# Sums of squares of q and k by matmuls at four column positions, and one tile of z_v moved between two halves of w_ada

## The chip, the cores and the metric

The kernel runs on one core of a Trainium2 chip. The metric is the device time of one execution in microseconds (us); lower is better.

## The reference, cut to what matters

One layer of a hybrid decoder is computed in float32 for 576 tokens: 512 of a prompt and 8 new sequences of 8. `h` is the normed input, scaled and shifted by rows of `mod`, which come from `w_ada`. `h @ w_in` gives, among others, `z_v` (1024 channels) and `z_qkv` (3072 channels: 8 heads of q, k and v, 128 each). The latter go through a causal convolution of four taps and SiLU; q and k are then normed over the 128 channels of a head.

```
mod = (jax.nn.silu(c) @ w_ada + b_ada).reshape(B, N_MOD, 1, D_MODEL)
h = rmsnorm(x, norm1) * (1 + sc1) + sh1
z = h @ w_in
zu, zv, zqkv, zz, zb, za, ga, gb = jnp.split(z, np.cumsum(IN_SIZES)[:-1].tolist(), axis=-1)
qkv, conv_new = causal_conv(zqkv, conv_buf, conv_w)
q, k, v = jnp.split(jax.nn.silu(qkv), [DN_QK, 2 * DN_QK], axis=-1)
q, k = l2norm(q...), l2norm(k...)        # x * rsqrt(sum(x * x, axis=-1) + EPS), per token and head
o, s_new = gated_delta_rule(q, k, v, g, beta, s0, min(DN_CHUNK, T))
```

The change touches how `sum(x * x)` over a head's channels is made for each token, head and each of q and k (16 sums for a token), and the order of some work in front of `z_v`.

## The kernel before, in words

The program has one stream of instructions for each engine and orders them by semaphores: an engine waits until a counter has reached a number, and everything behind that wait on the same engine waits as well. Each stream is in order. There are three phases, with a barrier between them; the change lies in the first two.

**phase_front.** `h` is kept with channels on partitions (`hT`, 8 chunks of 128 channels by 576 tokens). `z_v` is made by tiles of 128 tokens by 512 columns, each a sum over the 8 chunks (`zv_half(t, h)`, line 417: chunks 0 to 3 for h = 0, 4 to 7 for h = 1, tile t into its own PSUM bank). Chunks 4 to 7 of `hT` are scaled and shifted only once the second half of the first rows of `mod` is there. That half is made by `ada_first(i, 1)` for i = 0 and 1 (line 365; 16 matmuls of 32 output rows at four column positions each), from two pieces of `w_ada` that SP loads into the tiles `aT` and `vn`. VectorE then adds the bias (line 561), `mod_transposes(1)` (line 375) turns the rows, and VectorE and ScalarE scale and shift (lines 573 and 324). On PE the order by hand is, from line 430: the upper halves of z_v's tiles 0 and 1, `ada_first(0, 1)`, `ada_first(1, 1)`, the upper half of tile 2, `mod_transposes(1)`, the upper half of tile 3, then the lower halves; `ada(4)` and on (line 382) use slots of w_ada that SP reloads.

**phase_mid.** `z_qkv` is made by 24 blocks of 128 channels (`CH`: first the 8 of k, then the 8 of q, then v). Blocks 0 and 1 are plain products; the others go in 11 pairs i, with n = 2 + 2i and n + 1, each of seven products of halves (`product(i, k)`, line 1336, Strassen-like), whose results VectorE adds up (`pair_sums`, line 1687). `between(n)` (line 1292) puts small work on PE after product 3 and `between(n + 1)` after product 6. For a block, ScalarE makes the first tap of the convolution (`first_tap`), VectorE the other three (`convolve`), ScalarE the SiLU (`apply_silu`) into `qkvT`. VectorE's program for a pair is `pair_sums(i)`: the sums, `prepare(n)` ahead of the last one (line 1715, the sum with product 6), the convolutions, `prepare(n + 1)`. `prepare` holds the work on the gates and on the decay masks, spread over the blocks: on ScalarE `difference(t)` for n = 7 to 11 and the exponentials at n = 3, 6 and 12; on VectorE `mask_decay` for n = 13 to 17 and `raw` from n = 16.

The squares of block n, for the first 16 blocks: PE transposes the block by five pieces of tokens into PSUM (`qk_transposes(n)`, line 1270, in `between(n + 2)`; it waits for the SiLU of block n and for the square of block n - 1), and ScalarE squares each piece with a running sum along the channels (`square(n)`, line 1055: five activations with an accumulator, which lands in `m.ss`). GpSimd turns the sums into the norms of k (`gates`, after the 8 k blocks) and of q (`scales`). Five constants of that program: PLAIN is 2, PAIRS 11, NT 5, SEQ 512, TOK 576.

ScalarE's order in a pair (lines 1135 to 1148; `first_tap(n)` waits for VectorE's sum with product 5, `first_tap(n + 1)` for that with product 6, and the squares stand there for n up to 16):

```
apply_silu(n - 2)
stage_p1(i)
prepare(n)
apply_silu(n - 1)
square(n - 2)
first_tap(n)
first_tap(n + 1)
prepare(n + 1)
square(n - 1)
```

Of the kernel before, what the change touches and what calls it, by code (L numbers as in the profile page):

```python
# [17 lines left out]
SEQ = 512  # L18
# [5 lines left out]
H = 8  # L24
# [9 lines left out]
def tile_cols(t):  # L34
    return slice(128 * t, 128 * t + ROWS[t])
# [126 lines left out]
def phase_front(nc, m, ins, outs, st, psum):  # L162
# [5 lines left out]
    with ExitStack() as ctx:  # L168
# [60 lines left out]
        with nc.Block() as block:  # L229
# [127 lines left out]
            def _(pe):  # L357
# [7 lines left out]
                def ada_first(i, h):  # L365

                    pe.wait_ge(hslot[h][i], 32)
                    w = (late_ada if h else early_ada)[i].rearrange("p (c n) -> p c n", c=4)
                    for c in range(4):
                        for q in range(4):  # L370
                            last = te.matmul(psum[32 * q:32 * q + 32, 7, 256 * h:256 * h + 256], cT[:, 4 * i + c, :], w[:, c, 256 * q:256 * q + 256],
                                             start=i + c == 0, stop=i == 1 and c == 3, tile_position=(0, 32 * q))
                    last.then_inc(adamm, 1)
# [40 lines left out]
                pe.wait_ge(s1, 1)  # L414
                mod_transposes(0)

                def zv_half(t, h):

                    if t == 2 and h == 0:
                        pe.wait_ge(xev, 5)  # L420
                    for c in range(4 * h, 4 * h + 4):
                        if t == 0:
                            pe.wait_ge(hod if c % 2 else hev, c // 2 + 1)
                        last = te.matmul(psum[:, zv_bank(t), :], m.hT[:, c, tile_cols(t)], zv0[:, c, :], start=c == 0, stop=c == KC - 1)  # L424
                    if h:
                        last.then_inc(vmm, 1)
# [3 lines left out]
                zv_half(0, 0)  # L430
                zv_half(1, 0)
                ada_first(0, 1)
                ada_first(1, 1)
                zv_half(2, 0)
                mod_transposes(1)
                zv_half(3, 0)
                st.wait(pe, first)
                for i, (j, t) in enumerate(ZV_ORDER):
                    if i == 4:
# [286 lines left out]
def phase_mid(nc, m, ins, outs, st, psum):  # L726
# [12 lines left out]
    with ExitStack() as ctx:  # L739
# [4 lines left out]
        def at(name, shape, offset, dt=F32, start=None):  # L744
            return nc.alloc_sbuf_tensor_at(name, shape, dt, offset=(base if start is None else start) + offset)
# [1 line left out]
        aT = at("attnT", [128, 32, 128], 16384)  # L747
        T64 = at("T64", [128, 32, 64], 32768)
        wba, baT, sel = at("w_ba", [128, KC, 32], 32768), at("baT", [128, TOK], 33792), at("ba_sum", [128, 16], 36096)
        sqb, sqn = at("qk_sq", [128, 512], 36160), at("qk_sq_new", [64, 128], 38208)  # L750
        cout = at("conv_out", [HIST * (NB + 1), 2, 512], 32768)
        S1s, S2s = (at("S1", [128, 4, 128], 28672), at("S1_late", [128, 4, 128], 32768)), (at("S2", [128, 4, 128], 30720), at("S2_late", [128, 4, 128], 38720))
        U2s, U4 = (at("U2", [128, HALF], 27520), at("U2_late", [128, HALF], 34816)), at("U4", [128, HALF], 3 * 2304 + 4832 + 4832, start=zz_base)
# [14 lines left out]
        def small(name, shape):  # L768
            size = 4 * math.prod(shape[1:])
            small_at[0] += -(-size // 32) * 32  # L770
            return at(name, shape, small_at[0] - -(-size // 32) * 32)
# [10 lines left out]
        rr, egn, bm = small("rr", [128, NT, 16]), small("egl_new", [128, 64]), small("block_of_four", [64, 4])  # L782
        gmask, gcT, dtb, alog = small("g_masked", [64, 64]), small("gcT", [40, 128]), small("dtb", [128, H]), small("alog", [128, H])
        ms, fo = small("ms", [128, 2, 4]), small("fo", [128, 2, 4])
        qkvT, hT, zzT = m.qkvT, m.hT, m.zzT
        r_of = lambda t: r if t < NEW else qkvT[:, 0:H, 128:256]
        w_of = lambda t: w if t < NEW else qkvT[:, H:2 * H, 256:384]
# [4 lines left out]
        udiag, tdiag, u4 = sem("U_diag_stored"), sem("T_diag_stored"), sem("U_new_stored")  # L792
        scr, gcb = sem("gc_scratch"), sem("gc_broadcast")
        zmm, zev, hist, taken, conv, cstep, silu = (sem(n) for n in ("z_mm", "z_ev", "hist_staged", "last_taken", "conv_done", "conv_step", "silu_done"))
        qtr, qsq, init = sem("qk_tr"), sem("qk_squared"), sem("mid_init")
        pmm, win, p1d, sd4, td = sem("qkv_pair_mm"), sem("qkv_pair_sum"), sem("p1_staged"), sem("qkv_S_done"), sem("qkv_T_done")
        tap = sem("first_tap")
        bamm, baev, basum, bad = sem("ba_mm"), sem("ba_ev"), sem("ba_sum_mm"), sem("ba_done")
# [73 lines left out]
        with nc.Block() as block:  # L872
# [66 lines left out]
            def _(pool):  # L939
                p = nc.gpsimd  # L940
                p.memset(wba[:, :, :], 0.0).then_inc(init, 1)
                p.memset(m.ss[:, :, :], 1.0).then_inc(init, 1)
                p.memset(m.ba[:, :, :], 0.0).then_inc(init, 1)
                for x in (gc, gt):
                    p.memset(x[:, :, :], 0.0).then_inc(init, 1)
# [15 lines left out]

                def gates():

                    pool.wait_ge(qsq, 8)
                    pool.wait_ge(aprep, 8)
                    sk = m.ss[:, :, H:2 * H]
                    step(p.tensor_scalar(rr[:, :, 0:H], sk, EPS, None, ALU.add))
                    half = m.half[:, 0:40].rearrange("p (t h) -> p t h", h=H)
                    step(p.tensor_tensor(xa[:, :, :], rr[:, :, 0:H], half, ALU.pow))
                    step(p.tensor_tensor(rki[:, :, :], rr[:, :, 0:H], xa[:, :, :], ALU.mult))  # L970
                    step(p.tensor_tensor(ax[:, :, :], xa[:, :, :], xa[:, :, :], ALU.mult))
                    step(p.tensor_tensor(nnbk[:, :, :], beta[:, :, :], ax[:, :, :], ALU.mult))
                    step(p.tensor_scalar(nbk[:, :, :], nnbk[:, :, :], -1.0, None, ALU.mult))
                    step(p.tensor_tensor(kdec[:, :, :], kdec[:, :, :], nnbk[:, :, :], ALU.mult))
                    p.tensor_scalar(negc[:, :, :], egc[:, :, :], -1.0, None, ALU.mult).then_inc(nbd, 1)

                def scales():

                    pool.wait_ge(qsq, 16)
                    step(p.tensor_scalar(rr[:, :, H:2 * H], m.ss[:, :, 0:H], EPS, None, ALU.add))  # L980
                    half = m.half[:, 0:40].rearrange("p (t h) -> p t h", h=H)
                    step(p.tensor_tensor(cq[:, :, :], rr[:, :, H:2 * H], half, ALU.pow))
                    step(p.tensor_scalar(cq[:, :, :], cq[:, :, :], 128 ** -0.5, None, ALU.mult))
                    step(p.tensor_tensor(cq2[:, :, :], cq[:, :, :], cq[:, :, :], ALU.mult))
                    p.tensor_scalar(cq2[:, :, :], cq2[:, :, :], 1.0 / 128, None, ALU.mult).then_inc(qd, 1)
# [51 lines left out]
            def _(act):  # L1037
# [15 lines left out]
                    a.activation(qkvT[:, CH[n], SEQ:TOK].rearrange("p (b s) -> p b s", s=NS), newy(n), ACT.Silu).then_inc(silu, 1)  # L1053

                def square(n):
                    act.wait_ge(qtr, n + 1)
                    if n:
                        act.wait_ge(qsq, n)
                    for t in range(4):
                        cs = slice(128 * t, 128 * t + 128)  # L1060
                        a.activation(sqb[:, cs], psum[:, 4, cs], ACT.Square, accum_out=m.ss[:, t, CH[n]:CH[n] + 1])
                    a.activation(sqn[:, :], psum[0:64, 5, 0:128], ACT.Square, accum_out=m.ss[0:64, 4, CH[n]:CH[n] + 1]).then_inc(qsq, 1)

                def stage_p1(i):

# [69 lines left out]
                for i in range(PAIRS):  # L1135
                    n = PLAIN + 2 * i
                    if i:
                        apply_silu(n - 2)
                    stage_p1(i)
                    prepare(n)  # L1140
                    apply_silu(n - 1)
                    if n <= 16:
# [3 lines that stand above are left out]
                    prepare(n + 1)  # L1146
                    if n <= 16:
                        square(n - 1)
                apply_silu(NCH - 2)
                apply_silu(NCH - 1)  # L1150

# [115 lines left out]
            def _(pe):  # L1267
                te = nc.tensor

                def qk_transposes(n):  # L1270
                    pe.wait_ge(silu, n + 1)
                    if n:
                        pe.wait_ge(qsq, n)
                    for t in range(NT):
                        last = te.transpose(psum[0:ROWS[t], 4 + t // 4, 128 * (t % 4):128 * (t % 4) + 128], qkvT[:, CH[n], tile_cols(t)], m.ident[:, :])
                    last.then_inc(qtr, 1)

                def raw_products(i):
                    t, g = i // 2, i % 2
# [12 lines left out]
                def between(n):  # L1292
# [20 lines left out]
                    if n == 5:  # L1313
                        pe.wait_ge(prep, 6)
                        te.transpose(psum[0:40, 6, 0:128], gc[:, :, :].rearrange("p t h -> p (t h)"), m.ident[:, :]).then_inc(gctr, 1)
                        te.matmul(psum[:, 7, 0:64], m.blk[0][0:64, :], gmask[:, :], start=True, stop=True).then_inc(egm, 1)
                    if 2 <= n < 18:
                        qk_transposes(n - 2)
                    if n == 16:
                        pe.wait_ge(dmask, 1)  # L1320
                        pe.wait_ge(gcd, 1)
                        pe.wait_ge(aprep, 9)
# [46 lines left out]
                def v_transposes(i):  # L1369
                    t, g = i // 2, i % 2  # L1370
                    if i < 8 and i >= 2:
                        pe.wait_ge(vev, i - 1)
                    if i == 0:
                        pe.wait_ge(qsq, 16)
                        pe.wait_ge(silu, NCH)
                    for h in range(4):
                        last = te.transpose(bank(4 + g)[0:ROWS[t], h, :], vT(t, 4 * g + h), m.ident[:, :])
                    last.then_inc(vtr, 1)
# [1951 lines left out]
```

## Time and profile before

| what | value |
|---|---|
| median of 3 runs | 1150.08 us (1148.43 to 1152.04) |
| the profiled execution's own time | 1149.93 us |
| its span, first to last instruction | 1148.2 us |
| mean granted TensorE clock | 0.964 of 2.4 GHz |
| PE busy | 1066.7 us (93%) |
| VectorE, ScalarE, GpSimd busy | 606.6, 237.0, 154.4 us |

In the profile PE is TensorE's matmul, PEld its weight load, DVE VectorE, ACT ScalarE, POOL GpSimd, SP the engine that issues most DMAs. A plain matmul of float32 has two records in the trace, with a weight load each; a transpose has one. A matmul's record lasts longer than its stretch in the queue, as matmuls are pipelined: the time that a group takes is read from its start to the start of what follows. "L1275" is line 1275 of the kernel before. The granted clock is a share of 2.4 GHz.

### The profile page before, as it was taken

What the parts mean: (1) busy time and instruction counts of PE and PEld (TensorE: products, weight loads), DVE (VectorE), ACT (ScalarE), POOL (GpSimd) and SP (SyncE); (2) the same over time, 40 slices, a digit from 0 to 9 for tenths busy, and PEclk for the clock granted to TensorE, in tenths of its full rate; (3) what the DMA queues carried; (4) which work ended last, traced back from release to release, by engine and by line L of the source; (5) the groups of instructions that cost most, each with busy time, mean ns of one, the idle gap of its engine ahead of it and who ended that gap; (6) DMA issues with size and microseconds to landing.
All of it is one profiled execution on the core that took longest, in us unless ns stands there. A gap on an engine that the chain in (4) does not pass through costs nothing. (4 is left out here: it accounts for less than half of the span.)

```text
span 1148.2 us, 15183 instructions
## 1 busy us (share of the span) xinstructions
PE 1066.7 (93%) x5897; PEld 702.2 (61%) x5897; DVE 606.6 (53%) x1191; ACT 237.0 (21%) x662; POOL 154.4 (13%) x305
## 2 busy tenths in 40 slices
PE   5999998999999999998999999999996999997786
PEld 3355777777777877788767777774554333332222
DVE  3123737467797668266857455454456533332327
ACT  3110010377731222266210101000111000000002
POOL 3000500011413100033110000010001111211001
PEclk9899998999999999899999999999996999998998
DMA  9986643053434325223466523247967999999976
GB/s 334 346 261 185 216 79 77 9 140 78 74 74 74 77 45 119 29 76 93 154 215 169 95 74 74 74 152 314 362 248 276 405 420 416 419 418 418 415 295 222
DMA packets 98600, 230.19 MB, mean 200 GB/s; under 512 B 21461, under 2 KB 40206, under 8 KB 86596
## 3 DMA queue, kind: packets, MB, share of 16 engines
q1 hardware_dynamic: 88744, 206.37, 54.5%
q10 hardware_dynamic: 4804, 13.27, 3.5%
q0 software_dynamic: 4976, 9.52, 2.3%
q8 instruction: 49, 0.80, 0.3%
q14 instruction: 27, 0.22, 0.1%
HBM read 210.08 MB, written 27.27 MB: 207 GB/s over the span
## 5 line engine op out<-in xcount | busy, mean ns | idle before, releaser
L2828 PE MATMUL ps<-w_gate_up,xT 128*64 128x512 f32 x528 | 126.8, 618 | 11.9 <-DMA w_gate_up<-w_e_up 11.9
L696 PE MATMUL ps<-hT,w_ring 128*128 128x288 f32 x384 | 97.3, 414 | 3.7 <-PEq L105 3.7
L2828 PEld LDWEIGHTS ps<-w_gate_up,xT 128*64 128x64 f32 x528 | 40.4, 143 | 94.7 <-issue 78.7
L696 PEld LDWEIGHTS ps<-hT,w_ring 128*128 128x128 f32 x384 | 73.7, 194 | 23.9 <-issue 4.0
L2850 PE MATMUL ps<-w_down,actT 128*64 128x512 f32 x248 | 60.1, 613 | 8.3 <-DVE actT L3027 8.3
L1346 PE MATMUL ps<-hT,w_ring 128*128 128x288 f32 x264 | 67.7, 406 | 0.0
L1631 DVE SCALAR_TENSOR_TENSOR conv_y<-z_staged,convT,conv_y 128x600 f32<-128x600 f32 x72 | 59.7, 842 | 9.1 <-ACT conv_y L1081 7.3
L1346 PEld LDWEIGHTS ps<-hT,w_ring 128*128 128x128 f32 x264 | 49.3, 190 | 13.2 <-issue 0.5
L3023 DVE TENSOR_TENSOR act<-silu_gate,ps 128x256 f32<-128x256 f32 x17 | 7.2, 421 | 92.9 <-ACT silu_gate L2806 92.9
L2806 ACT ACTIVATE silu_gate<-ps 128x256 f32<-128x256 f32 x17 | 6.5, 384 | 221.3 <-PE ps L2828 221.3
L2990 DVE SCALAR_TENSOR_TENSOR y_block<-ps,slot_of_prompt,g_prompt 128x1024 f32<-128x1024 f32 x16 | 20.5, 1284 | 43.6 <-PE ps L2850 43.6
L2768 POOL DMA_INDIRECT pair_scratch<-y_block,pairs x16 | 16.1, 1009 | 194.8 <-DVE y_block L2992 194.8
L2850 PEld LDWEIGHTS ps<-w_down,actT 128*64 128x64 f32 x248 | 17.3, 140 | 40.0 <-issue 28.7
L2310 PE MATMUL ps<-T_mixers,w_ring 128*128 128x288 f32 x128 | 33.6, 406 | 0.0
L2482 DVE TENSOR_TENSOR pair_sums<-pair_sums,ps 128x288 f32<-128x288 f32 x14 | 6.4, 454 | 50.6 <-PE ps L2310 50.6
L1081 ACT ACTIVATE conv_y<-z_staged,convT 128x600 f32<-128x600 f32 x24 | 19.1, 796 | 67.7 <-DVE z_staged L1711 58.9
L1412 PE MATMUL ps<-hT,w_ring 128*128 128x288 f32 x128 | 32.8, 411 | 0.0
L2340 PE MATMUL ps<-w_ring,mT 128*128 128x512 f32 x64 | 30.5, 627 | 2.3 <-issue 2.3
L424 PE MATMUL ps<-w_ring,hT 128*128 128x512 f32 x64 | 31.3, 645 | 1.2 <-DVE hT L573 1.2
L1412 PEld LDWEIGHTS ps<-hT,w_ring 128*128 128x128 f32 x128 | 23.7, 190 | 10.5 <-issue 3.0
L2340 PE MATMUL ps<-w_o_second,mT 128*128 128x512 f32 x64 | 28.7, 596 | 0.0
L2310 PEld LDWEIGHTS ps<-T_mixers,w_ring 128*128 128x128 f32 x128 | 24.3, 190 | 6.7
(588 smaller groups left out, 2025.4 us busy)
## 6 DMA issues: line engine op xcount, KB each, us to landing
w_ring<-w_in SPq DMA_DIRECT2D x15, 2048.0 KB, 13.9
w_down<-w_e_down SPq DMA_DIRECT2D x30, 1024.0 KB, 19.3
w_gate_up<-w_e_gate SPq DMA_DIRECT2D x28, 1024.0 KB
w_gate_up<-w_e_up SPq DMA_DIRECT2D x28, 1024.0 KB
w_ada_slots<-w_ada SPq DMA_DIRECT2D x8, 2048.0 KB, 8.9
w_gate_up<-w_e_gate SPq DMA_DIRECT2D x10, 512.0 KB, 23.1
w_gate_up<-w_e_up SPq DMA_DIRECT2D x10, 512.0 KB, 24.6
pair_scratch<-zero_rows SPq DMA_DIRECT2D x1, 4608.0 KB, 17.5
```

What stands on the lines that cost most here:

```text
L424: last = te.matmul(psum[:, zv_bank(t), :], m.hT[:, c, tile_cols(t)], zv0[:, c, :], start=c == 0, stop=c == KC - 1)
L696: last = nc.tensor.matmul(psum[:, bank + hf, 0:HALF], w[:, c, 128 * q:128 * q + 128], x[:, c, HALF * hf:HALF * hf + HALF], start=c == 0, s ...
L1081: a.activation(y[:, n % 2, 0:TAPPED], stage(n)[:, 0:TAPPED], ACT.Copy, scale=m.convT[:, CH[n]:CH[n] + 1]).then_inc(tap, 1)
L1346: last = te.matmul(psum[:, k % 4, 0:HALF], w[:, c, :], x(c), start=c == 0, stop=c == 3)
L1412: last = te.matmul(psum[:, b, 0:HALF], w0[:, c, 128 * n:128 * n + 128], hT[:, c, HALF * hf:HALF * hf + HALF], start=c == 0, stop=c == KC - 1)
L1631: v.scalar_tensor_tensor(out, stage(n)[:, j:j + TAPPED], wt, out, ALU.mult, ALU.add).then_inc(cstep if j < HIST else conv, 1)
L2310: last = te.matmul(psum[:, n % 8, 0:HALF], w[:, c, :], x[:, c, :], start=c == 0, stop=c == 3)
L2340: last = te.matmul(psum[:, i % 4, :], mT[:, c, tile_cols(tile)], wo[j][:, c, :], start=c == 0, stop=c == KC - 1)
L2768: p.indirect_dma_start(out=m.y_dram[:, :], out_offset=bass.IndirectOffsetOnAxis(ap=m.pairs[:, block_pair(s):block_pair(s) + 1], axis=0), i ...
L2828: last = te.matmul(psum[side(u), s % 2, :], xT[:, c, side(u)], gu[s % GU_BUFS][:, u, :, c, :], start=c == 0, stop=c == KC - 1)
L2850: last = te.matmul(psum[side(u), 4 + hf, :], aT[:, s % 2, c, side(u)], down_rows(s, u, c)[:, 512 * hf:512 * hf + 512], start=c == 0, stop= ...
L2990: v.scalar_tensor_tensor(rows, psum[:, 4:6, :], prompt[:, c:c + 1], gate, ALU.mult, ALU.mult).then_inc(rows_gated, 1)
```

## The change

In the front the upper half of z_v's tile 2 moves ahead of `ada_first(1, 1)`, and that of tile 3 is cut in two, with `mod_transposes(1)` between.

In the mid phase the five transposes and five activations of a block go. ScalarE squares the block as it lies in SBUF, channels on partitions (`square(n)`: one activation of 128 by 576 into one of two buffers `sqT`, once the SiLU of the block is there and the sums of block n - 2 have been made). PE sums over the channels by matmuls with `pick`, a matrix of 32 columns of which one is ones, so that block n's sums land in row n % 8 of a PSUM group and eight blocks add up in it (`sum_squares(n)`: four matmuls at the four column positions, 128 tokens each, and a fifth for the 64 new tokens; it waits for the square of block n). After 8 blocks ScalarE copies the sums to SBUF (`keep_sums`), PE transposes them (`sum_transposes`: two transposes), and ScalarE copies them into `m.ss` (`keep_ss`); `gates` and `scales` wait for that (`ssd`). GpSimd sets `pick` by two memsets at the phase's start.

```diff
+                def zv_half(t, h, lo=0, hi=4):
...
-                    for c in range(4 * h, 4 * h + 4):
+                    for c in range(4 * h + lo, 4 * h + hi):
...
                 ada_first(0, 1)
+                zv_half(2, 0)
                 ada_first(1, 1)
-                zv_half(2, 0)
+                zv_half(3, 0, 0, 2)
                 mod_transposes(1)
-                zv_half(3, 0)
+                zv_half(3, 0, 2, 4)
...
+                p.memset(pick[:, :], 0.0).then_inc(picked, 1)
+                pool.wait_ge(picked, 1)
+                p.memset(pick[:, 8:9], 1.0).then_inc(picked, 1)
...
                 def gates():
-                    pool.wait_ge(qsq, 8)
+                    pool.wait_ge(ssd, 1)
...
                 def scales():
-                    pool.wait_ge(qsq, 16)
+                    pool.wait_ge(ssd, 2)
...
                 def square(n):
-                    act.wait_ge(qtr, n + 1)
-                    if n:
-                        act.wait_ge(qsq, n)
-                    for t in range(4):
-                        cs = slice(128 * t, 128 * t + 128)
-                        a.activation(sqb[:, cs], psum[:, 4, cs], ACT.Square, accum_out=m.ss[:, t, CH[n]:CH[n] + 1])
-                    a.activation(sqn[:, :], psum[0:64, 5, 0:128], ACT.Square, accum_out=m.ss[0:64, 4, CH[n]:CH[n] + 1]).then_inc(qsq, 1)
+                    act.wait_ge(silu, n + 1)
+                    if n >= 2:
+                        act.wait_ge(qsm, n - 1)
+                    a.activation(sqT[:, n % 2, :], qkvT[:, CH[n], :], ACT.Square).then_inc(qsq, 1)
+
+                def keep_sums(k):
+                    act.wait_ge(qsm, 8 * k + 8)
+                    if k:
+                        act.wait_ge(sstr, k)
+                    a.copy(sums[:, 0:128], psum[:, 4, 0:128])
+                    a.copy(sums[0:32, 128:192], psum[0:32, 5, 0:64]).then_inc(sev, 1)
+
+                def keep_ss(k):
+                    act.wait_ge(sstr, k + 1)
+                    to, b = H * (1 - k), 6 - k
+                    a.copy(m.ss[:, 0:4, to:to + H], psum[:, b, 128:256].rearrange("p (t h) -> p t h", h=32)[:, :, 0:H])
+                    a.copy(m.ss[0:64, 4, to:to + H], psum[0:64, b, 256:256 + H]).then_inc(ssd, 1)
...
                     stage_p1(i)
+                    if n in (10, 18):
+                        keep_sums(n // 18)
                     prepare(n)
...
                         square(n - 1)
+                    if n in (10, 18):
+                        keep_ss(n // 18)
...
-                def qk_transposes(n):
-                    pe.wait_ge(silu, n + 1)
-                    if n:
-                        pe.wait_ge(qsq, n)
-                    for t in range(NT):
-                        last = te.transpose(psum[0:ROWS[t], 4 + t // 4, 128 * (t % 4):128 * (t % 4) + 128], qkvT[:, CH[n], tile_cols(t)], m.ident[:, :])
-                    last.then_inc(qtr, 1)
+                def sum_squares(n):
+
+                    k = n % 8
+                    pe.wait_ge(qsq, n + 1)
+                    pe.wait_ge(picked, 2)
+                    if n == 8:
+                        pe.wait_ge(sev, 1)
+                    row = pick[:, 8 - k:40 - k]
+                    for q in range(4):
+                        te.matmul(psum[32 * q:32 * q + 32, 4, 0:128], row, sqT[:, n % 2, 128 * q:128 * q + 128],
+                                  start=k == 0, stop=k == 7, tile_position=(0, 32 * q))
+                    te.matmul(psum[0:32, 5, 0:64], row, sqT[:, n % 2, SEQ:TOK], start=k == 0, stop=k == 7, tile_position=(0, 0)).then_inc(qsm, 1)
+
+                def sum_transposes(k):
+                    pe.wait_ge(sev, k + 1)
+                    if k == 0:
+                        pe.wait_ge(gcd, 1)
+                    te.transpose(psum[:, 6 - k, 128:256], sums[:, 0:128], m.ident[:, :])
+                    te.transpose(psum[0:64, 6 - k, 256:288], sums[0:32, 128:192], m.ident[0:32, 0:32]).then_inc(sstr, 1)
...
+                    if n in (10, 18):
+                        sum_transposes(n // 18)
                     if 2 <= n < 18:
-                        qk_transposes(n - 2)
+                        sum_squares(n - 2)
                     if n == 16:
+                        pe.wait_ge(ssd, 1)
```

The first product of the v transposes waits for `ssd` in place of `qsq`, and the buffers `qk_sq` and `qk_sq_new` give way to `sqT`, `sums` and `pick`.

## Rows read from the trace of the kernel before

**Rows 1.** The page, busy time of each engine, its share and its instructions.

```profile
PE 1066.7 (93%) x5897; PEld 702.2 (61%) x5897; DVE 606.6 (53%) x1191; ACT 237.0 (21%) x662; POOL 154.4 (13%) x305
```

**Rows 2.** Busy time by stretch: length, PE, PEld, DVE, ACT, POOL, clock, DMA, GB/s.

```profile
226.00:342.00 116.00, 112.29 (x524) 88.92 (x523) 88.11 (x187) 74.03 (x267) 28.23 (x55) 1.00 0.41 93
```

**Rows 3.** PE's waits from 226 to 342 us: total, times, longest.

```profile
PE ps L1284 <- DVE attnT L1647: 1.7, 1, 1.7
PE ps L1275 <- ACT qkvT L1053: 1.6, 1, 1.6
PE ps L1315 <- DVE g_masked L1675: 0.3, 1, 0.3
```

**Rows 4.** Time line of PE in the front: start, length, engine, line, idle before.

```profile
36.67 1.93 PE L371 MATMUL ps<-aT,cT 128*32 128x256 f32 x32
41.18 2.41 PE L371 MATMUL ps<-vn,cT 128*32 128x256 f32 x32 [2.58 <-DMA vn<-w_ada]
43.52 4.87 PE L424 MATMUL ps<-w_ring,hT 128*128 128x512 f32 x8
48.23 0.38 PE L379 MATMUL ps<-ident,mod 128*128 128x128 f32 x2
48.45 10.46 PE L424 MATMUL ps<-w_ring,hT 128*128 128x512 f32 x24
```

**Rows 5.** Busy time by stretch in the front, columns as in rows 2.

```profile
43.60:46.00 2.40, 2.40 (x3) 1.09 (x4) 0.42 (x1) 0.00 (x0) 0.00 (x0) 0.52 1.06 382
```

**Rows 6.** Time line of the weight loads around ada(4).

```profile
57.89 0.19 PEld L424 LDWEIGHTS ps<-w_ring,hT 128*128 128x128 f32 x1 [0.24 <-issue]
58.84 1.69 PEld L389 LDWEIGHTS ps<-w_ada_slots,cT 128*32 128x32 f32 x64 [0.76 <-issue]
...
60.73 0.30 PEld L424 LDWEIGHTS ps<-w_ring,hT 128*128 128x128 f32 x2 [0.20 <-issue]
```

**Rows 7.** The DMAs of line 83: length of issue, first and last start, landing.

```profile
L83 SPq DMA_DIRECT2D w_ring<-w_in x2: 5811/5997/6183, 3.2 to 22.0; - x2
...
DMA to landing us min/median/max: 21.8/22.2/22.5
```

**Rows 8.** The DMAs of line 227, in the same form.

```profile
L227 SPq DMA_DIRECT2D w_ada_slots<-w_ada x8: 367/368/9200, 31.0 to 131.3; - x8
...
DMA to landing us min/median/max: 7.7/8.9/20.7
```

**Rows 9.** Time line of PE in the pairs of the mid phase.

```profile
226.90 0.71 PE L1275 MATMUL ps<-ident,qkvT 128*128 128x128 f32 x5
...
253.95 0.71 PE L1275 MATMUL ps<-ident,qkvT 128*128 128x128 f32 x5
254.49 2.11 PE L1346 MATMUL ps<-T,w_ring 128*128 128x288 f32 x8
...
260.31 0.71 PE L1275 MATMUL ps<-ident,qkvT 128*128 128x128 f32 x5
...
335.68 0.71 PE L1275 MATMUL ps<-ident,qkvT 128*128 128x128 f32 x5
```

**Rows 10.** Time line of ACT in the pairs of the mid phase.

```profile
234.59 0.26 ACT L1061 ACTIVATE qk_sq<-ps 128x128 f32<-128x128 f32 x1
...
261.00 0.80 ACT L1081 ACTIVATE conv_y<-z_staged,convT 128x600 f32<-128x600 f32 x1 [0.17 <-DVE z_staged L1715]
...
264.05 0.26 ACT L1061 ACTIVATE qk_sq<-ps 128x128 f32<-128x128 f32 x1
...
295.30 1.28 ACT L1123 ACT_TABLE_LOAD   x1
...
302.32 0.63 ACT L1052 ACTIVATE qkvT<-conv_y 128x512 f32<-128x512 f32 x1
...
339.96 0.26 ACT L1061 ACTIVATE qk_sq<-ps 128x128 f32<-128x128 f32 x1
```

**Rows 11.** Time line of POOL, the power of gates().

```profile
292.23 7.28 POOL L969 TENSOR_TENSOR xa<-rr,minus_half 128x40 f32<-128x40 f32 x1
```

More of the change, by code:

```diff
@@ L415, in _ @@
                 mod_transposes(0)
-                def zv_half(t, h):
+                def zv_half(t, h, lo=0, hi=4):
                     if t == 2 and h == 0:
                         pe.wait_ge(xev, 5)
-                    for c in range(4 * h, 4 * h + 4):
+                    for c in range(4 * h + lo, 4 * h + hi):
                         if t == 0:
@@ L749, in phase_mid @@
         wba, baT, sel = at("w_ba", [128, KC, 32], 32768), at("baT", [128, TOK], 33792), at("ba_sum", [128, 16], 36096)
-        sqb, sqn = at("qk_sq", [128, 512], 36160), at("qk_sq_new", [64, 128], 38208)
+        top = m.q_base + 126144
+        sqT = at("qk_sq", [128, 2, TOK], 0, start=top)
+        sums, pick = at("square_sums", [128, 192], 4608, start=top), at("pick_row", [128, 40], 5376, start=top)
         cout = at("conv_out", [HIST * (NB + 1), 2, 512], 32768)
@@ L784, in phase_mid @@
         ms, fo = small("ms", [128, 2, 4]), small("fo", [128, 2, 4])
+        assert base + small_at[0] <= top
         qkvT, hT, zzT = m.qkvT, m.hT, m.zzT
@@ L794, in phase_mid @@
         zmm, zev, hist, taken, conv, cstep, silu = (sem(n) for n in ("z_mm", "z_ev", "hist_staged", "last_taken", "conv_done", "conv_step", "silu_done"))
-        qtr, qsq, init = sem("qk_tr"), sem("qk_squared"), sem("mid_init")
+        qsm, qsq, init = sem("qk_summed"), sem("qk_squared"), sem("mid_init")
+        picked, sev, sstr, ssd = sem("pick_row_set"), sem("square_sums_kept"), sem("square_sums_tr"), sem("square_sums_done")
         pmm, win, p1d, sd4, td = sem("qkv_pair_mm"), sem("qkv_pair_sum"), sem("p1_staged"), sem("qkv_S_done"), sem("qkv_T_done")
@@ L1373, in v_transposes @@
                     if i == 0:
-                        pe.wait_ge(qsq, 16)
+                        pe.wait_ge(ssd, 2)
                         pe.wait_ge(silu, NCH)
```

## The prediction
> **What bounds the kernel now.** I read the page first, then the list of PE's waits, then the time lines of PE and ACT in the two places that the diff touches, and last the granted clock there. The page has PE busy for 93% of 1148.2 us [rows 1]: what lengthens or shortens PE's queue moves the end. In the q, k, v stage the stretch from 226 to 342 us holds the work between the end of the first and the start of the ninth pair, so seven of the eight pairs that take squares; PE is busy there for 112.3 of 116.0 us at granted clock 1.00, ACT for 74.0 [rows 2], and the list of PE's waits in it is three lines, 1.7, 1.6 and 0.3 us [rows 3]. So PE paces this stage. ACT's squares, though long, cost nothing at present: PE only asks for the square of one channel block earlier, which was done a while ago.
>
> **Front: z_v's third tile.** PE ends the first late half of w_ada at 38.60 (36.67 plus 1.93), stands 2.58 us for the DMA of the second, starts it at 41.18 and needs 2.41 us [rows 4]. The stretch after it has granted clock 0.52, that is the 1.2 GHz level for nearly all of it [rows 5]. At the full level the second half would take 1.93 as the first did, 0.48 less. Eight z_v records take 4.71 us there (43.52 to 48.23); 24 of them at the full level take 10.39 (48.45 to 58.84, [rows 4, 6]), so eight take 3.46, 1.25 less. After the change z_v's third tile (eight records) stands in the gap: PE comes to the second half at 42.06, 0.88 after its weights landed, and neither the wait nor the fall of the clock behind it remains: 2.58 + 0.48 + 1.25 = 4.31 us. Two chunks of the fourth tile (1.7 us) cover VectorE's bias addition ahead of mod_transposes(1), the other two its scale and shift. Next in line are DMAs: the lower rows of zv0, issued at 22.0, land at most 22.5 later, at 44.5 [rows 7], and PE wants them at about 47.6; the w_ada slot issued at 31.0 lands at most 20.7 later, at 51.7 [rows 8], and PE wants it at 54.5. I take -4.2. Bounds: -2.6, if the clock falls all the same, and -4.4.
>
> **Mid: PE's own work.** Five transposes go for each of 16 blocks: from 253.95 to 254.49, 0.54 us [rows 9]. Four matmuls of 32 output rows and 128 columns side by side come, and one of 64 columns at the first of the four positions. The nearest rows are the w_ada group of the same shape: 32 matmuls (64 records) from 58.84 to 60.73, 1.89 us, 0.24 for each four. Its first weight load came after 0.76 us of standing, where the plain one before it has 0.24 [rows 6]: it wasn't pulled ahead of the running matmul. I read from the rows' ends that this costs 0.1 us on the way in and 0.2 on the way out. One small group then costs 0.24 + 0.11 + 0.3 = 0.65; I take 0.64, 0.10 more than now, 16 times: +1.6. Bounds: without any price of the switch 0.24 + 0.06 = 0.30 each (-3.8), with twice the price 0.95 (+6.5). The two sum_transposes bring four small transposes and two more switches, +0.6 (0.3 to 1.2).
> The Trainium skill (TensorEngine Tiling (Array Packing), Tiling Modes) says that a change of the tiling mode drains TensorE; the late weight load in [rows 6] agrees, and by it this term is the +1.6. The same page's Overview, a speed of up to four from four column tiles, taken alone would make it -3.8 and the total 5 us less.
>
> **Mid: the wait that is added.** This is the large term. Before, between(n) asked for the SiLU of block n-2; now it asks for its square, made on ACT. ACT's order in a pair is square(n-2), first_tap(n), first_tap(n+1), prepare(n+1), square(n-1). first_tap(n+1) waits for VectorE's sum of product 6 of the same pair, and PE asks for square(n-1) directly after product 6. So in each of the eight pairs n = 2 to 16 PE must stand through VectorE's sum, the tap, prepare(n+1) and the square. The trace of before has all of it: the first activation of square(n-1) shows when ACT gets there, the transposes show when PE does.
> - n = 2: PE 226.90, ACT 234.59, behind prepare(3) and its table loads: 7.69 us [rows 9, 10].
> - n = 6: PE 260.31, ACT 264.05, behind eight difference activations: 3.74 [rows 9, 10]. The pairs n = 8 and 10 are alike, the latter with smaller ones; I take 3.7 and 3.3.
> - n = 4 and 12: prepare(n+1) is empty. The tap starts 0.69 after PE's end (260.31 to 261.00, [rows 9, 10]) and holds ACT for 0.7: 1.4.
> - n = 16: PE 335.68, ACT 339.96, since mask_decay and raw stand on VectorE ahead of the sum: 4.28 [rows 9, 10]. n = 14 has mask_decay alone: 2.9.
>
> To each the square itself is added. No row has 576 columns; a SiLU of 512 took 0.63 and a tap of 600 0.80 [rows 10]. I take 0.70, and 0.06 for the signal. The waits are then 8.45, 2.15, 4.5, 4.45, 4.05, 2.15, 3.65 and 5.05 in order of n: 34.5. The two waits of before go (3.3): 31.2.
> One wait at an even place is new: at n = 12 prepare holds ACT from 295.30 to 302.32 [rows 10], before silu(11) and square(10). Counted from PE's resuming, ACT needs product 0 of the pair and comes to prepare after 3.1 us (0.64 for the sums, 1.94 for the product, the rest two signals and a copy), and ends square(10) after 3.1 + 7.0 + 0.7 + 0.76 = 11.5. PE is there after 0.64 and four products, 7.8 (24 records take 5.82, 254.49 to 260.31, [rows 9]): 8.4. So +3.1 (0 to 4). At the other even places ACT is there in time by the same count. Sum of the waits: +34.3, bounds 28 and 38. POOL's gates() now waits for keep_ss(0); its 7.28 us power [rows 11] delays stage_history(12), which first_tap(12) needs, but that tap stands behind square(10) and product 5, some 16 us after PE resumes. The memset of pick hides behind the first two projections. Where PE stands, VectorE and ACT gain time, but they have nothing to give back beyond the two waits already taken off.
>
> **The clock.** In the front 2.58 us of standing was followed by the 1.2 GHz level, which cost 0.48 + 1.25 = 1.73 us [rows 4, 5]; the two short waits of the mid stage were followed by none [rows 2, 3]. All nine new waits are longer than those two, seven of them longer than the front's. If each of the nine costs what the front's did, 16; I take 10, as part of a slow stretch may lie in the wait itself and the shortest may cost none. Bounds 0 and 16.
>
> **Sum.** -4.2 + 1.6 + 0.6 + 34.3 + 10 = +42.3. Against the profiled execution's own 1149.93 us (0.15 under the median of 1150.08) that is 1192 us.
>
> **Rivals.**
> - *The squares are in time, and the change is faster.* Place: ACT at square(n-1). It decides if ACT gets there before PE ends product 6. Then the two old waits go (-3.3), the front gives -4.2, and PE's work moves by between -3.5 and +2.2: 1139 to 1145. For it: ACT's five activations for a block become one. Against it: the tap alone needs product 6, so no speed of ACT helps. Chance 0.05.
> - *The waits come, the clock stays.* For it: 116 us at 1.00 with short waits. Then +32.3: 1182. Against it: the front. Chance 0.2.
> - *Each wait at its dear end, each with a slow stretch, small groups at 0.95*: 38 + 16 + 6.5 + 1.2 - 2.6 = +59: 1209. Chance 0.1.
> - *The waits vanish in other standing later and the front's gain alone is left, or both cancel*: 1146 to 1153. The list of waits has too little to absorb them. Chance 0.03.
>
> **How the numbers follow.** The forecast at 1192 has 0.62. The range 1177 to 1205 takes in the forecast with its bounds of waits and clock and the rival without the clock; the dear end lies partly outside. A change under 0.3%, 3.4 us, is about what a measurement of this kernel can't tell from none. Faster by more 0.05, within it 0.03, slower 0.92.
>
> **What would show it.** In the profile after: PE idle ahead of the sums of squares, released by ACT's Square, in eight pairs, near 8 us in the first and 4 to 5 where the difference activations stand; granted clock near 0.5 in stretches behind them; no idle of PE ahead of the second late half of w_ada; 0.64 us for the five matmuls with their switches. I am wrong if PE runs through from product 6 into the next pair, if the five matmuls take under 0.3, or if the front's gain is lost in a wait for zv0 or w_ada.

## The result and the profile after

The changed kernel took 1195.81 us in the median of 3 runs (1194.07 to 1196.87), the kernel before 1150.08: a ratio of 1.0382, 95% interval 1.0354 to 1.0410. Forecast were 1192 us, 1177 to 1205, slower. The profiled execution took 1194.07 us, with a span of 1192.4, 44.2 more than before.

The page first, its line of busy times and one line of its costliest groups:

```profile
PE 1081.4 (91%) x5981; PEld 707.5 (59%) x5981; DVE 607.9 (51%) x1191; ACT 226.4 (19%) x526; POOL 152.3 (13%) x307
...
L1301 PE MATMUL ps<-qk_sq,pick_row 128*32 128x128 f32 x128 | 8.0, 327 | 35.1 <-ACT qk_sq L1067 35.1
```

Against [rows 1] PE is busy for 14.7 us more, ACT for 10.6 less and with 136 instructions fewer. ACT did get cheaper. The second line says why that bought nothing: ahead of the sums of squares PE stood for 35.1 us, all of it released by ACT's square.

The first line of the list of PE's waits, 120 to 470 us (total, times, longest); in [rows 3] no wait was longer than 1.7 us:

```profile
PE ps L1301 <- ACT qk_sq L1067: 35.1, 9, 8.2
```

The time line of PE shows the nine one by one (start, length, engine, line, and in brackets the idle before):

```profile
209.96 4.15 PE L1383 MATMUL ps<-hT,w_ring 128*128 128x288 f32 x16
...
233.71 0.65 PE L1301 MATMUL ps<-qk_sq,pick_row 128*32 128x128 f32 x8 [8.24 <-ACT qk_sq L1067]
234.14 0.42 PE L1303 MATMUL ps<-qk_sq,pick_row 128*32 128x64 f32 x2
234.49 6.53 PE L1383 MATMUL ps<-hT,w_ring 128*128 128x288 f32 x16
...
254.36 0.43 PE L1301 MATMUL ps<-qk_sq,pick_row 128*32 128x128 f32 x8 [1.11 <-ACT qk_sq L1067]
254.60 0.27 PE L1303 MATMUL ps<-qk_sq,pick_row 128*32 128x64 f32 x2
254.81 4.15 PE L1383 MATMUL ps<-hT,w_ring 128*128 128x288 f32 x16
258.79 4.04 PE L1383 MATMUL ps<-T,S 128*128 128x288 f32 x16
262.76 0.43 PE L1301 MATMUL ps<-qk_sq,pick_row 128*32 128x128 f32 x8
263.00 0.28 PE L1303 MATMUL ps<-qk_sq,pick_row 128*32 128x64 f32 x2
263.21 2.21 PE L1383 MATMUL ps<-T,w_ring 128*128 128x288 f32 x8
...
273.58 0.66 PE L1301 MATMUL ps<-qk_sq,pick_row 128*32 128x128 f32 x8 [4.28 <-ACT qk_sq L1067]
...
294.37 0.65 PE L1301 MATMUL ps<-qk_sq,pick_row 128*32 128x128 f32 x8 [4.29 <-ACT qk_sq L1067]
...
314.83 0.66 PE L1301 MATMUL ps<-qk_sq,pick_row 128*32 128x128 f32 x8 [3.86 <-ACT qk_sq L1067]
...
327.78 0.43 PE L1301 MATMUL ps<-qk_sq,pick_row 128*32 128x128 f32 x8 [3.06 <-ACT qk_sq L1067]
...
337.90 0.43 PE L1301 MATMUL ps<-qk_sq,pick_row 128*32 128x128 f32 x8 [1.95 <-ACT qk_sq L1067]
...
357.94 0.43 PE L1301 MATMUL ps<-qk_sq,pick_row 128*32 128x128 f32 x8 [3.44 <-ACT qk_sq L1067]
...
381.20 0.65 PE L1301 MATMUL ps<-qk_sq,pick_row 128*32 128x128 f32 x8 [4.84 <-ACT qk_sq L1067]
```

Eight of the nine are for an odd block's square; the one at 327.78 is the even place n = 12 of the forecast. Compare the sixteen matmul records of line 1383 behind the first wait with those behind the second: 6.53 us and 4.15. The granted clock in the stretch behind each wait, by the view of busy time by stretch (columns as in rows 2):

```profile
233.70:239.30 5.60, 5.59 (x20) 4.08 (x21) 0.00 (x0) 2.60 (x5) 0.00 (x0) 0.50 0.93 151
254.40:258.80 4.40, 4.40 (x27) 3.47 (x28) 3.61 (x6) 2.50 (x5) 0.97 (x2) 1.00 0.01 4
273.60:276.90 3.30, 3.30 (x15) 2.39 (x16) 1.18 (x2) 0.59 (x2) 0.21 (x1) 0.50 1.04 251
294.40:297.40 3.00, 3.00 (x15) 2.21 (x16) 1.16 (x2) 0.58 (x2) 0.21 (x1) 0.51 0.00 0
314.80:317.80 3.00, 2.97 (x15) 2.18 (x16) 1.65 (x2) 0.78 (x4) 2.72 (x2) 0.50 1.05 172
328.10:331.50 3.40, 3.40 (x13) 2.35 (x9) 0.00 (x0) 0.00 (x0) 0.00 (x0) 0.50 0.00 0
338.30:341.70 3.40, 3.40 (x13) 2.50 (x8) 3.33 (x6) 0.78 (x2) 0.93 (x2) 0.50 0.00 0
358.80:362.20 3.40, 3.40 (x9) 2.40 (x8) 3.33 (x7) 0.78 (x2) 1.02 (x2) 0.50 0.98 258
381.20:386.10 4.90, 4.90 (x28) 4.53 (x29) 4.79 (x13) 0.78 (x2) 0.97 (x2) 0.50 0.01 3
```

Behind eight of the nine PE worked at the 1.2 GHz level; behind the shortest, 1.11 us, it did not. In the kernel before the same work ran at 1.00 [rows 2]. In the first wait, the longest, the clock had fallen before PE was back (0.51 from 229.0 to 233.7 us); in the wait at n = 6 it had not (1.00 from 269.3 to 273.5), and it fell as the sums began.

The time line of ACT says what the late squares stand behind, here in the pairs n = 2 and n = 6:

```profile
231.58 1.28 ACT L1123 ACT_TABLE_LOAD   x1
232.87 0.21 ACT L1123 ACTIVATE alog<-alog 128x8 f32<-128x8 f32 x1
232.99 0.67 ACT L1067 ACTIVATE qk_sq<-qkvT 128x576 f32<-128x576 f32 x1
...
261.66 0.24 ACT L1061 ACTIVATE qkvT<-conv_y 128x64 f32<-128x64 f32 x1
...
269.82 0.80 ACT L1099 ACTIVATE conv_y<-z_staged,convT 128x600 f32<-128x600 f32 x1 [0.17 <-DVE z_staged L1752]
270.52 2.43 ACT L1105 ACTIVATE LT<-LT,gc 128x128 f32<-128x128 f32 x8
272.86 0.67 ACT L1067 ACTIVATE qk_sq<-qkvT 128x576 f32<-128x576 f32 x1
```

The square of block 5 read data that had been ready since its SiLU, which ended near 261.9 (261.66 plus 0.24); it was made at 272.86, behind a tap that waits for PE's last product of the pair, and behind eight activations for the decay masks. PE wanted it at 269.30.

Where the 44.2 us came from: the front brings the middle's first pair 1.54 us earlier (211.50 before, 209.96 after); from there to the product behind the last of these waits PE took 128.51 us before (211.50 to 340.01) and 175.59 after (209.96 to 385.55), 47.08 more; the rest of the program gave 1.3 back. The 47.08 are, by rows: 35.1 of new waits less the 3.4 that went, 16 groups at 0.10, 0.35 for the first transposes of the sums, and the low clock, some 14 (measured below): 47.7, 0.6 more than was found.

### The profile page after: what moved, and what is told of

The parts are those of the page before. It is cut to its first block and busy times, and to the rows that moved or that the text cites. A ratio compares the mean times of both kernels' runs of the same rounds, so it can differ in the third digit from the quotient of the medians.

```text
span 1192.4 us, 15220 instructions
## 1 busy us (share of the span) xinstructions
PE 1081.4 (91%) x5981; PEld 707.5 (59%) x5981; DVE 607.9 (51%) x1191; ACT 226.4 (19%) x526; POOL 152.3 (13%) x307
## 5 line engine op out<-in xcount | busy, mean ns | idle before, releaser
L697 PE MATMUL ps<-hT,w_ring 128*128 128x288 f32 x384 | 97.7, 415 | 3.7 <-PEq L105 3.7
L697 PEld LDWEIGHTS ps<-hT,w_ring 128*128 128x128 f32 x384 | 73.9, 195 | 24.1 <-issue 4.0
L1383 PE MATMUL ps<-hT,w_ring 128*128 128x288 f32 x264 | 77.9, 451 | 0.0
L1383 PEld LDWEIGHTS ps<-hT,w_ring 128*128 128x128 f32 x264 | 55.5, 214 | 17.4 <-issue 1.1
L1301 PE MATMUL ps<-qk_sq,pick_row 128*32 128x128 f32 x128 | 8.0, 327 | 35.1 <-ACT qk_sq L1067 35.1
L1449 PE MATMUL ps<-hT,w_ring 128*128 128x288 f32 x128 | 32.8, 411 | 0.0
L1002 POOL COPY conv_last<-z_staged 128x3 f32<-128x3 f32 x24 | 10.7, 444 | 170.6 <-DVE z_staged L1748 140.9
L1449 PEld LDWEIGHTS ps<-hT,w_ring 128*128 128x128 f32 x128 | 23.8, 190 | 10.5 <-issue 3.0
```

The lines of the kernel that those rows point to most:

```text
L697: last = nc.tensor.matmul(psum[:, bank + hf, 0:HALF], w[:, c, 128 * q:128 * q + 128], x[:, c, HALF * hf:HALF * hf + HALF], start=c == 0, s ...
L1383: last = te.matmul(psum[:, k % 4, 0:HALF], w[:, c, :], x(c), start=c == 0, stop=c == 3)
L1449: last = te.matmul(psum[:, b, 0:HALF], w0[:, c, 128 * n:128 * n + 128], hT[:, c, HALF * hf:HALF * hf + HALF], start=c == 0, stop=c == KC - 1)
```

## The experiments

Theory A was that PE waits because of the place of the square in ACT's order, and that the low clock follows the waits. Theory B was that the small groups or the changed mode of PE (tiles of 32 output columns) are the cost. Each run's ratio is to the kernel before, measured beside it on the same chip, where that took 1153 us.

**Both squares early.** All that moves is ACT's order:

```diff
                     if i:
                         apply_silu(n - 2)
+                    if n <= 16:
+                        square(n - 2)
                     stage_p1(i)
...
                     apply_silu(n - 1)
                     if n <= 16:
-                        square(n - 2)
+                        square(n - 1)
                     first_tap(n)
                     first_tap(n + 1)
                     prepare(n + 1)
-                    if n <= 16:
-                        square(n - 1)
```

> The changed kernel with its two squares of a pair moved on ScalarE: each stands directly behind the SiLU of its own block, ahead of the taps. Nothing else is touched. Theory A (TensorE waits because the square stands behind other ScalarE work, and the low clock follows the waits): most of the 35.1 us of waits at L1301 goes, with it the low stretches behind them (about 15 us of the 44 that the span grew by); with the small groups (16 x 0.10 = 1.6) and the two transposes of the sums (0.6) left, and the front at -2 to -4 against before, the time is 1146 to 1151, with 0 to 3 us of waits at L1301. Theory B (the groups of small matmuls or what they do to the clock are the cost, and the waits only show it): the waits may go, the time stays at 1180 or more.

Measured: 1149.17 us in the median of 12 (1146.96 to 1153.29), ratio 0.9974 (0.9955 to 0.9994). The list of PE's waits has, where 35.1 stood:

```profile
PE ps L1301 <- ACT qk_sq L1067: 1.1, 1, 1.1
```

The stretch of 175.59 us is 129.64 here. The whole loss, 1.0382 to 0.9974, hung on where one activation of 0.67 us for each block stands in a queue. Theory B is out: the same small groups, the same switches, and no loss. Nor does the middle gain anything: its stretch took 128.51 us before and takes 129.64, and a ratio under 1 is what the front's move gives by itself (below).

**Only the odd square early.**

```diff
                     if n <= 16:
                         square(n - 2)
+                    if n <= 16:
+                        square(n - 1)
                     first_tap(n)
                     first_tap(n + 1)
                     prepare(n + 1)
-                    if n <= 16:
-                        square(n - 1)
```

> The changed kernel with only the odd square of a pair moved: it stands directly behind the even one, ahead of the taps; the even one stays behind the SiLU of the odd block. Theory A: eight of the nine waits are for the odd square and go; the even square now is what TensorE meets too early, with a wait of some 0 to 2 us at four or five even places and 3 to 5 at the place that already waits 3.06: 8 to 12 us of waits in sum, some low clock behind the longer ones, 1154 to 1168 us. Theory B: 1180 or more. If A holds and the waits in sum are under 3 us, the even square's place costs nothing, and the time is that of the run with both squares early.

Measured: 1152.89 us (10 runs, 1149.74 to 1161.82; the profiled one itself took 1160.1), ratio 1.0012 (0.9986 to 1.0038). Waits of 6.3 us are left, where 8 to 12 were expected, and two in place of six or so: 1.92 at n = 4 and the one that the forecast had found at n = 12:

```profile
304.87 0.66 PE L1301 MATMUL ps<-qk_sq,pick_row 128*32 128x128 f32 x8 [4.36 <-ACT qk_sq L1067]
```

So A holds, and the even square's place costs at two places, not at four or five: at the others ACT was there in time, as the forecast's count had it. The median lies 1 us under the range given.

**The waits filled.** The changed kernel with matmuls of the identity while PE would stand:

```diff
+FILL = {1: 36, 3: 4, 5: 18, 7: 18, 9: 15, 10: 11, 11: 6, 13: 13, 15: 20}
...
                     k = n % 8
+                    for _ in range(FILL.get(n, 0)):
+                        te.matmul(psum[:, 4, 0:128], m.ident[:, :], m.ident[:, :], start=False, stop=False)
                     pe.wait_ge(qsq, n + 1)
```

> The changed kernel with plain 128x128x128 matmuls of the identity, ahead of nine groups of sums, where TensorE waits (36, 4, 18, 18, 15, 11, 6, 13 and 20 of them, each about as long as 0.21 us): they add the identity to the open sums, so the norms are off by a little. The squares stay late, so TensorE still can't pass before they come. Theory A1 (eight low stretches, about 15 us, follow from TensorE standing idle): the clock holds through the middle, and the time falls by 10 to 15 to 1180 to 1186 us while the squares come as late as before. Theory A2 (the low stretches do not come from the idle time, or cost nothing because TensorE then waits for the square anyhow): 1192 to 1198.

Measured: 1181.4 us (1179.91 to 1181.94), ratio 1.0245 (1.0205 to 1.0285). The time line of PE at the first wait, and the busy time from 225 to 380 us:

```profile
225.69 8.20 PE L1297 MATMUL ps<-ident 128*128 128x128 f32 x72
234.09 0.42 PE L1304 MATMUL ps<-qk_sq,pick_row 128*32 128x128 f32 x8 [0.20 <-ACT qk_sq L1068]
234.34 0.28 PE L1306 MATMUL ps<-qk_sq,pick_row 128*32 128x64 f32 x2
234.54 4.15 PE L1386 MATMUL ps<-hT,w_ring 128*128 128x288 f32 x16
```

```profile
225.00:380.00 155.00, 151.25 (x908) 123.39 (x906) 95.35 (x202) 66.16 (x142) 27.08 (x56) 1.00 0.31 70
```

The sums begin at 234.09 in place of 233.71, as late as before, and the sixteen records behind them last 4.15 us in place of 6.53. Of the waits for the square 3.4 us are left in sum. The clock is 1.00 throughout (0.89 from 225 to 390 us in the changed kernel). The stretch that took 175.59 us takes 161.49, so useless work on PE made it 14.1 us shorter. The rows of the changed kernel say the same: the sums and what follows them took 14.1 us longer behind the eight waits than the same rows at 1.00. The whole profiled execution is 12.1 us shorter (1194.07 to 1181.94), and the ratios, 1.0382 less 1.0245, make it 15.8 us, which their intervals leave uncertain by some 5. The clock's part of the loss is some 14 us. A1 holds.

**The two parts alone.** The front alone is the kernel before with the diff's lines of `zv_half`; the middle alone is the changed kernel with those lines undone:

```diff
                 ada_first(0, 1)
-                zv_half(2, 0)
                 ada_first(1, 1)
-                zv_half(3, 0, 0, 2)
+                zv_half(2, 0)
                 mod_transposes(1)
-                zv_half(3, 0, 2, 4)
+                zv_half(3, 0)
```

> The kernel before with only the move in the front: the third tile of z_v in two halves between the late halves of w_ada; the middle keeps its transposes. The prediction's term for it was -4.2 (bounds -2.6 to -4.4). If the term holds: 1146 us (1145.7 to 1147.5). If what the profile of the changed kernel shows is in the move itself (3.64 us won up to ada(4), of which 1.68 is given back by a low stretch at 78.9), 1148 us. If that low stretch is another run's accident, 1146.5.

Measured: 1149.17 us (12 runs, 1141.87 to 1152.06), ratio 0.9959 (0.9937 to 0.9980), that is -2.3 to -7.3 us.

> The changed kernel with the front as it was before, so that only the middle is changed. The changed kernel stands at 1.0382 of before, the front alone at 0.9959: if the two parts add, the middle alone is 1.042 (48 us, 1198 to 1201 where before takes 1150 to 1153). If the front's gain in the changed kernel was the 2 us that its profile shows at the start of the middle, 1.040. Under 1.038 only if the front's move cost the changed kernel something.

Measured: 1198.99 us, ratio 1.0406 (1.0371 to 1.0440), with 34.6 us of waits. The parts add within their intervals. How much the front gives is not settled closely: the interval holds the forecast's 4.2, and the profiles scatter. Here are the nine of them (us; the first late half of w_ada is `ada_first(0, 1)`, the wait behind its start is PE's for the second half, and the last wait is PE's ahead of `ada(4)`, L389):

| run | first late half starts | wait for the second | w_ada slot issued | `ada(4)` starts | wait ahead of it | middle's first pair starts |
|---|---|---|---|---|---|---|
| before | 36.67 | 2.58 | 31.05 | 58.84 | 0 | 211.50 |
| middle alone | 36.49 | 2.85 | 31.29 | 58.93 | 0 | 210.94 |
| changed | 35.36 | 0.78 | 34.10 | 55.20 | 0.84 | 209.96 |
| both squares early | 37.28 | 0 | 33.22 | 55.95 | 0.52 | 208.77 |
| odd square early | 35.01 | 0.97 | 33.94 | 57.09 | 2.90 | 212.94 |
| front alone | 34.95 | 0.73 | 33.80 | 57.11 | 3.22 | 212.98 |
| waits filled | 35.29 | 0.58 | 33.84 | 56.15 | 2.06 | 210.35 |
| groups twice | 35.24 | 0.39 | 33.05 | 56.14 | 2.29 | 210.33 |
| sums in pairs | 37.00 | 0 | 31.39 | 55.37 | 0.23 | 208.22 |

With the front's move PE starts `ada(4)` earlier in every run, by 1.7 to 3.6 us, and ahead of it meets a transfer that it does not meet in the two runs without the move. From the start of the first late half to `ada(4)` PE took 22.17 us before, 2.58 of it standing; with both waits taken out it took 18.1 to 18.2 in all seven runs with the move, some 4.0 less. So the move itself is worth 4.0 us each time, and the two waits take back 0.2 to 4.0 of it. In the run of the front alone the row is

```profile
57.11 3.22 PE L389 MATMUL ps<-w_ada_slots,cT 128*32 128x128 f32 x64 [3.22 <-DMA w_ada_slots<-w_ada]
```

with a group that lasts 3.22 us where the one of [rows 6] took 1.89: a wait of 3.22, and the low level behind it (0.58 from 57.1 to 60.2 us). The gain at the start of the middle is then anything from 3.3 us to a loss of 1.5. SP issued the slot's load 2 to 3 us later in six of the seven runs with the move; the load ahead of it in SP's queue (line 78, into `w_ring`) took 4.86 to 5.58 us to issue in these six and 3.13 to 3.25 in the three others. Why it did stays open.

**A group twice, and two blocks at one stop.** Both build on the run with both squares early.

```diff
-                    if 2 <= n < 18:
+                    if 2 <= n < 18 and n % 2:
+                        sum_squares(n - 3)
                         sum_squares(n - 2)
```

> The run with both squares early, and TensorE takes the sums of two blocks together, at the odd places alone: eight stops of ten small matmuls in place of sixteen of five. Theory C (half of a small group's 0.64 us is the way into the narrow tiles and back, which a stop pays once however many rows it has): eight stops less at about 0.3 us each, 2.4 us under the run with both squares early, and the wait of the first odd place (1.09) stays: 0.9974 - 0.0021 = 0.995 of before, 1143 to 1148 us where before takes 1150 to 1153. Theory D (the 0.64 is all streaming): the same as with both squares early, 0.997. Slower than 1.000 if the even blocks' squares, which now wait a place longer to be read, hold up ScalarE.

```diff
+                    for again in range(2):
+                        first, last = k == 0 and again == 0, k == 7 and again == 1
...
```

> The run with both squares early, and every group of five small matmuls is issued twice in a row (the sums come out doubled, and the norms with them). Theory C (of 0.64 us about 0.33 is streaming, 0.31 the way in and back): the stop grows by some 0.33 us, 16 x 0.33 = 5.3 us: 1.0020 of before. Theory D (all streaming): 16 x 0.64 = 10 us, 1.006. If the stop is all way in and back, nothing: 0.997.

The price of a stop (PE leaving the plain products for a group of small matmuls) is read from the start of sixteen records of the products to the start of the product behind them. Without a stop (the time line of PE, sums in pairs):

```profile
260.41 4.04 PE L1384 MATMUL ps<-T,S 128*128 128x288 f32 x16
264.29 2.10 PE L1384 MATMUL ps<-T,w_ring 128*128 128x288 f32 x8
```

with a stop of five (both squares early):

```profile
261.49 4.04 PE L1383 MATMUL ps<-T,S 128*128 128x288 f32 x16
...
265.91 2.21 PE L1383 MATMUL ps<-T,w_ring 128*128 128x288 f32 x8
```

with a stop of ten (groups twice):

```profile
264.71 4.04 PE L1386 MATMUL ps<-T,S 128*128 128x288 f32 x16
...
269.46 2.21 PE L1386 MATMUL ps<-T,w_ring 128*128 128x288 f32 x8
```

That is 3.88, 4.42 and 4.75 us, and behind a stop the first product lasts 0.11 longer. Five cost 0.54 + 0.11 = 0.65, ten 0.87 + 0.11 = 0.98: the second five cost 0.33, so 0.32 of each stop is the way in and out. Theory C holds by the rows. The time of the groups taken twice, 1153.17 us, ratio 1.0001 (0.9981 to 1.0022), is 0.0027 or 3.1 us over the run with both squares early, where C wants 5.3 and D 10; its interval reaches C and not D. The way in and out rests on the rows; the time alone speaks only against D. The sums in pairs took 1146.37 us (9 runs), ratio 0.9930 (0.9903 to 0.9957), where 0.995 was expected. One point of that expectation was wrong: the wait of 1.09 us in the run with both squares early is at an even place (n = 4), where the block's SiLU stands behind four table loads. With no sums asked for there, PE met the same late ACT at its next request, the copy that frees a product's bank:

```profile
234.13 2.18 PE L1384 MATMUL ps<-T,w_ring 128*128 128x288 f32 x8 [1.22 <-ACT z_staged L1088]
```

Sums in pairs with early squares has the lowest median of these versions, 0.7% under the kernel before. Much of that is the front's move: the intervals of the two ratios, 0.9930 and 0.9959, overlap. In the profile the stretch that took 128.51 us before and 129.64 with both squares early takes 126.68 (208.22 to 334.90), so the middle's own gain over the kernel before is 1.8 us.

## Why the prediction came out as it did

**The wait that is added** was the large step, and it held, place by place. In order of n = 2 to 16 the odd squares were forecast at 8.45, 2.15, 4.5, 4.45, 4.05, 2.15, 3.65, 5.05 and came at 8.24, 1.11, 4.28, 4.29, 3.86, 1.95, 3.44, 4.84; the even one at n = 12 was forecast at 3.1 and came at 3.06. Seven are 0.2 us too high: the wait counts from the end of the last product's record, 0.17 after the point at which the transposes of before started (1.13 less 0.96), and square and signal took 0.72 (272.86 to 273.58) for the 0.76 taken. The one at n = 4 is 1.0 too high: there PE has two small steps for the gates to do ahead of the sums (from 252.59 to 253.25), and 0.33 us of wait ahead of them, which the count took for nothing. In sum 35.1 in place of 37.6. That the squares alone were at fault the run with both squares early shows.

**The clock** was mis-sized: 10 was taken out of bounds of 0 and 16, and the run with the waits filled puts it at some 14. Eight of nine waits were followed by the low level, at 1.8 us each, where the row of the front gave 1.73 for one; eight times that would have been 13.8. Of the two reasons for taking less one held, that the shortest wait might cost nothing. The other, that part of a slow stretch might lie in the wait, did not bear: in the first wait such a part was there, but behind all eight PE was back at work with the clock still at 0.50. The rival by which the clock stays (1182) is what the filled run brings about: 1181.4 us where the kernel before took 1153.

**PE's own work.** A small group was forecast at 0.64 and measured 0.65, of which 0.3 for the way in and out was a reading of row ends; 0.32 is what the groups taken twice show. The Trainium skill (TensorEngine Tiling (Array Packing), Tiling Modes) says that a change of mode drains TensorE; the 0.32 us agrees with that and gives it a size for this kernel. The streaming alone, 0.33, would have made the sums of squares cheaper than the five transposes at 0.54.

**The front** is the step that missed by its rows. It said that PE would come to the second half 0.88 us after its weights, and it stood 0.78, as PE came to it at 40.92 in place of 42.06 (the first half began 1.31 us earlier, in work that the diff leaves as it was); and that the w_ada slot, issued at 31.0, would land before PE wants it, and it was issued at 34.10 and PE stood 0.84. What the step took from one execution, the times at which PE reached the halves and SP issued the slot, was not the same in the next. The size was right: 4.0 us without the two waits, for the 4.2 taken. By its time the front alone lies around the forecast, -2.3 to -7.3 for -4.2; in the changed kernel's profile it is -3.64 at `ada(4)`, 1.31 of it from the earlier start, and -1.54 at the middle. The lower figure has its reason in the time line of PE:

```profile
78.08 0.24 PE L470 MATMUL ps<-ident,ws_new 64*64 64x64 f32 x1
78.25 7.11 PE L456 MATMUL ps<-w_ring,hT 128*128 128x512 f32 x12
```

Twelve records took 7.11 us where eight took 3.46 in the forecast's own count, 5.2 for twelve: a low stretch behind short transposes, with no wait, which the execution before did not have. It is no accident of one execution: from 78 to 88 us the granted clock is 0.83 in five of the seven runs with the move, the five in which PE also stood for the second late half, and 1.00 in the other two and in the two runs without the move. Why is open; the prediction had no term for it.

The sum: 34.3 forecast for the waits and 31.7 found, 10 and some 14 for the clock, -4.2 and -1.5 for the front at the middle's start, 2.2 and 2.0 for PE's own work, and -1.3 in the rest of the program, for which there was no term. That the total came out only 2 us under the time of the profiled execution is luck, as the terms erred to both sides; that the kernel got slower, by this wait and the clock behind it, is not.

## What to carry to other kernels

When an operation moves to an engine that has time to spare, look at what stands ahead of it in that engine's order, and at who asks for it: ACT worked 10.6 us less and PE stood 35 us more. Count a wait of the engine that paces the kernel with what the clock takes behind it, here some 14 us on 35. Group small tiles by stops, since each stop has its price whatever stands in it.

## What was not expected of the hardware

The fall of the clock is not told by a wait's length alone. Waits of 1.65 and 1.73 us in the kernel before were followed by none, one of 1.95 in the changed kernel by one, and one of 1.92 with only the odd square early again by none. A wait of 1.83 us for `attnT` was followed by the low level with both squares early (the second eight transposes behind it took 1.82 us for 1.06), and the same wait of 1.83 with only the odd square early was not. A forecast can put a price on such waits in sum, with bounds, but not one by one.
